# Two layers of a hybrid encoder trunk on eight cores: pairs of cores share 128 tokens, every projection in plain f32

**Trace summary.** How to read it: one execution, slowest core, us unless ns; L and a number is a source line. 1 busy time by engine, 2 the same in 40 slices (tenths; PEclk the granted TensorE clock), 3 DMA queues, 4 the chain that set the end, 5 groups by cost and what they waited for, 6 DMA issues and landing times.

```text
span 921.3 us, 11525 instructions; the slowest of 8 cores (919.1 to 921.3 us)
## 1 busy us (share of the span) xinstructions
PE 770.4 (84%) x4605; PEld 629.9 (68%) x4605; DVE 535.8 (58%) x1123; ACT 264.9 (29%) x435; POOL 0.2 (0%) x4
## 2 busy tenths in 40 slices
PE   4089998799899879999799987999899955777765
PEld 2089988799899879999688766887799511231321
DVE  0946554524489966552699988989689632410000
ACT  1121100000201034210787767877601130030100
POOL 0000000000000000000000000000000000000000
PEclk9589999999899979999799999999999988889999
DMA  9999999999999999999999999999999999999995
GB/s 278 331 332 334 328 329 339 335 333 336 336 336 334 332 332 333 334 328 332 333 336 338 330 334 336 337 334 332 333 334 335 330 334 335 335 339 331 338 336 197
DMA packets 42250, 303.10 MB, mean 329 GB/s; under 512 B 4691, under 2 KB 5076, under 8 KB 5590
## 3 DMA queue, kind: packets, MB, share of 16 engines
q1 hardware_dynamic: 41760, 301.22, 96.9%
q10 hardware_dynamic: 438, 1.16, 0.4%
HBM read 302.10 MB, written 0.26 MB: 328 GB/s over the span
## 4 chain that ended last, share of the span: by engine, by line
DMA 42%; PE 37%; DVE 16%; ACT 3%; issue 2%; SPq 0%; ACTq 0%; DVEq 0%
DMA ring<-stream_in 40%; PE bank L596 20%; PE bank L704 5%; DVE ada_buf L1358 5%; PE bank L705 4%; PE bank L706 4%; DVE ring_lo L1403 3%; DMA small<-small_in 2%; DVE conv_out L1591 2%; DVE odd_taps L1591 2%; PE bank L614 1%; ACT w_hi L1076 1%; PE bank L639 1%; DVE rms L1369 0%; ACT square L1066 0%
## 5 line engine op out<-in xcount | busy, mean ns | idle before, releaser
L596 PE MATMUL bank<-h,ring 128*128 128x128 f32 (+3 forms) x2176 | 308.0, 303 | 40.9 <-ACT h L1094 29.4
L596 PEld LDWEIGHTS bank<-h,ring 128*128 128x128 f32 x2176 | 300.9, 197 | 49.3 <-ACT h L1094 26.9
L1358 DVE SCALAR_TENSOR_TENSOR ada_buf<-ada_buf,cond 128x1024 f32<-128x1024 f32 x144 | 171.1, 1220 | 18.6 <-DMA ada_buf<-ada_in 18.6
L1403 DVE TENSOR_TENSOR ring_lo<-ring,w_hi 128x1024 fp32r<-128x1024 f32 x132 | 155.3, 1223 | 18.4 <-ACT w_hi L1076 17.8
L1076 ACT ACTIVATE w_hi<-ring 128x1024 fp32r<-128x1024 f32 x132 | 135.8, 1062 | 55.6 <-PE bank L704 28.4
L614 PE MATMUL bank<-ring,h 128*64 128x512 f32 (+2 forms) x384 | 76.5, 534 | 43.3 <-DMA ring<-stream_in 41.4
L614 PEld LDWEIGHTS bank<-ring,h 128*64 128x64 f32 x384 | 25.9, 141 | 89.2 <-DMA ring<-stream_in 55.5
L704 PE MATMUL bank<-w_hi,h_hi 128*128 128x512 f32 x192 | 74.8, 390 | 11.1 <-DVE h_lo L1392 6.5
L706 PE MATMUL bank<-ring_lo,h_hi 128*128 128x512 f32 x192 | 74.0, 386 | 0.0
L705 PE MATMUL bank<-w_hi,h_lo 128*128 128x512 f32 x192 | 74.0, 385 | 0.0
L596 PE MATMUL bank<-first_act,ring 128*128 128x192 f32 x352 | 59.4, 332 | 3.7 <-DMA ring<-stream_in 3.7
(11 more groups left out here) (204 smaller groups left out, 659.2 us busy)
## 6 DMA issues: line engine op xcount, KB each, us to landing
ring<-stream_in SPq DMA_DIRECT2D x214, 1024.0 KB, 32.8
ada_buf<-ada_in SPq DMA_DIRECT2D x72, 1024.0 KB, 30.0
ring<-stream_in SPq DMA_DIRECT2D x2, 512.0 KB, 31.4
x<-x_in ACTq DMA_DIRECT2D x1, 768.0 KB, 12.3
small<-small_in ACTq DMA_DIRECT2D x1, 290.5 KB, 19.3
out_x<-end_x SPq DMA_DIRECT2D x2, 128.0 KB, 1.7
mats<-ident_in ACTq DMA_DIRECT2D x1, 64.0 KB, 15.3
cond<-c_in ACTq DMA_DIRECT2D x1, 4.0 KB
```

What stands on the lines that cost most here:

```text
L596: mm = nc.tensor.matmul(out, ring[slot_at(b)][:, i, :], rhs, start=start, stop=stop)
L1358: V.scalar_tensor_tensor(w, w, 1.0, cond[:], ALU.mult, ALU.mult, accum_out=mods[:, i:i + 1]).then_inc(mod_cols.sem, 1)
L1403: V.tensor_tensor(ring_lo[slot_at(b)][:, i:i + HALF_BLOCK, :], ring[slot_at(b)][:, i:i + HALF_BLOCK, :], w_hi[g % HI_BUFS][:].bitcast(F32) ...
```

**Old kernel.**

| what | before |
|---|---|
| time, median of 3 | 913.3 us |
| span of the profiled execution, slowest core | 921.3 us (its cores 919.1 to 921.3) |
| TensorE matmul busy | 770.4 us (84%) |
| VectorE busy | 535.8 us (58%) |
| ScalarE busy | 264.9 us (29%) |
| read from HBM | 302.10 MB, 328 GB/s over the span |
| queue of the weight stream | 96.9% of 16 engines |
| mean granted TensorE clock, die 0 and die 1 | 0.936, 0.949 |

**Task.**

```python
for l in range(DEPTH):
    mod = (cond @ ada_w[l] + ada_b[l])            # 9 vectors of 1024: "conditioning"
    h = modulate(rmsnorm(x, ffn1_norm[l]), sh1, sc1)
    x = x + 0.5 * g1 * swiglu(h, ffn1_wi[l], ffn1_wo[l])
    h = modulate(rmsnorm(x, mix_norm[l]), sh2, sc2)
    proj = h @ w_in                                # 3840 columns: q k v, pool, conv, short conv
    merged = sum(sigmoid(h @ w_gate + b)[branch] * (branch_value @ branch_wo))   # 4 branches
    x = x + g2 * (merged @ w_o)
    h = modulate(rmsnorm(x, ffn2_norm[l]), sh3, sc3)
    x = x + 0.5 * g3 * swiglu(h, ffn2_wi[l], ffn2_wo[l])
```

**Patch.** Four groups of 128 tokens take the place of eight of 64, and two cores work on each group. Both compute everything up to the last FFN's second projection; of that one each core computes 4 of the 8 output tiles (the tiles and the channels of x are ordered so that one program serves both). With 128 tokens of its own and 128 before them a core works on 256, 192 or 128 columns, 160 or 224 where only the convolution's halo is needed. `split_ffn`, `first_ffn`, `tail_ffn`, `halves` and the fp32r parts go; one `ffn` with stationary f32 weights does all four FFNs. The branches are taken in another order, with the convolution branch last, and its taps for two of its four channel groups run between the other branches. The conditioning rows are reduced only during the start and the first three FFNs. The ring has 13 slots.

```diff
-T = 3 * CHUNK
+SHARE = 2
+OWN = SHARE * CHUNK
+T = OWN + 2 * CHUNK
+FIRST = (0, CHUNK)
 OUT = (CHUNK, 2 * CHUNK)
-NEAR = OUT[0]
-N = T - NEAR
+HALO = (32, 96)
+N = T - OUT[0]
+END_MS = range(0, DK, SHARE)
...
+START = tuple((FIRST[l], FIRST[l], OUT[l]) for l in range(LAYERS))
...
-SLOTS = 14
+SLOTS = 13
...
-BRANCHES = ("sc", "conv", "pool", "attn")
+BRANCHES = ("sc", "pool", "attn", "conv")
...
-ADA_STEPS = LAYERS * MODS * DK
+ADA_STEPS = (LAYERS * MODS - 1) * DK + len(END_MS)
...
-    spread("start", 0, 2, ADA_FIRST)
-    spread("units", 0, FK, 48)
+    spread("start", 0, 1, ADA_FIRST)
+    spread("units", 0, FK, 44)
     spread("out", 0, DK, 16)
-    spread("conv", 0, 4, 4)
-    spread("proj", 0, PROJ_PLACES, 14)
-    spread("branch", 0, 4 * DK, 20)
-    spread("ffn1", 0, FFN_HALVES, 6, at_once=ADA_BLOCK)
-    spread("conv", 1, 2, 4)
-    spread("proj", 1, PROJ_PLACES, 4)
-    spread("tail", 1, TAIL_PLACES, 12)
+    spread("units", 1, FK, 44)
+    spread("units", 2, FK, 20)
...
+            def ffn(l, f):
+                fi, s = 2 * l + f, 2 * f
+                t0 = START[l][s]
+                norm(l, s)
                 for n in range(FK):
...
+                    pair(l, s, (l, "ffn", f, n), t0, ffn_done, n == 0)
+                    if (fi, n) == (0, 2):
+                        spread_rows()
+                for j, _ in enumerate(out_tiles(l, s)):
+                    out = claim((l, "out", s, j))
                     for kk in range(FK):
...
+                        if j == 0:
+                            pe.wait_ge(act_ready.sem, act_ready(fi, kk))
+                        weigh(out[:, 0:T - t0], ffn_act[:, kk, 0:T - t0], kk == 0, kk == FK - 1,
+                              out_done if kk == FK - 1 else None)
...
             act.dma_start(cond[0:1, :], io["c"]).then_inc(cond_loaded.sem, 16)
+            act.dma_start(small[:], io["small"]).then_inc(small_loaded.sem, 16)
             act.dma_start(x[:], io["x"]).then_inc(x_loaded.sem, 16)
             act.dma_start(masks[0:1, :], io["masks"]).then_inc(masks_loaded.sem, 16)
             act.dma_start(angle_i[0:1, :], io["positions"]).then_inc(positions_loaded.sem, 16)
             act.dma_start(ident, io["ident"]).then_inc(ident_loaded.sem, 16)
-            act.dma_start(small[:], io["small"]).then_inc(small_loaded.sem, 16)
```

More of the change, by code:

```diff
@@ L165 @@
 ADA_AT = ada_schedule()
[L166 to L176, removed]
 def used_up(place):
-    kind, l, n = place
+    kind, f, n = place
     if kind == "start":
         return -BLOCK
+    begin = f // 2 * LAYER_TILES + f % 2 * (LAYER_TILES - FFN_TILES)
     if kind == "units":
[L185 to L194, removed]
+        return begin + (n + 1) * 2 * DK + 12
+    return begin + 2 * FK * DK + (n + 1) * FK + 6
 def load_order():
@@ L249, in trunk_program @@
         square = sb("square", [P, DK, T])
[L250 to L254, removed]
+        after = place[0]
+        place[0] = square_at
+        probs = sb("probs", [P, QT * CHUNKS[0], P])
+        assert place[0] <= after
+        place[0] = after
         rms = sb("rms", [P, T])
@@ L272, in trunk_program @@
         rope_tab = sb("rope_tab", [P, 2, T])
-        rows = sb("rows", [P, ROWS, 512])
         region = place[0]
-        w_hi = [sb(f"w_hi{i}", [P, HALF_BLOCK, P], F32R) for i in range(HI_BUFS)]
-        h_hi, h_lo = sb("h_hi", [P, DK, N], F32R), sb("h_lo", [P, DK, N], F32R)
-        act_hi, act_lo = sb("act_hi", [P, FK, N], F32R), sb("act_lo", [P, FK, N], F32R)
+        ffn_act = sb("ffn_act", [P, FK, T])
+        silu = [sb(f"silu{i}", [P, T]) for i in range(2)]
         region_end = place[0]
         place[0] = region
[L282 to L291, removed]
+        gate_at = place[0]
         conv_gate = sb("conv_gate", [P, 4, T])
         conv_a = [sb(f"conv_a{i}", [P, T]) for i in range(2)]
+        after = place[0]
+        place[0] = gate_at
+        probs_t = sb("probs_t", [P, QT * CHUNKS[0], P])
+        assert place[0] <= after
+        place[0] = after
         sc_c = [sb(f"sc_c{i}", [P, T]) for i in range(2)]
@@ new lines, in trunk_program, with pv_at, claimed, ffn_claims @@
+        PV = (((0, 2), (2, 3)), ((0, 2),))
+        def pv_at(l, n):
+            return sum(len(x) for x in PV[:l]) + n
+        claims = []
+        def claimed(key, signal, l, i=0):
+            claims.append((key, signal, signal(l, i)))
+        def ffn_claims(l, f):
+            s = 2 * f
+            claimed((l, "norm", s), rms_ready, l, s)
+            for n in range(FK):
+                claimed((l, "ffn", f, n), act_ready, 2 * l + f, n)
+                if (l, f, n) == (0, 0, 2):
+                    claimed(("positions",), positions_read, 0)
+                    for i in range(len(MASK_PARTS)):
+                        claimed(("masks", i), masks_ready, 0, i)
+            for j, _ in enumerate(out_tiles(l, s)):
+                claimed((l, "out", s, j), x_updated, l, s * DK + j)
@@ L431, in mixer_uses, with out_tiles, mixer_claims @@
+        def out_tiles(l, s):
+            return END_MS if (l, s) == (LAYERS - 1, 2) else range(DK)
+        def mixer_claims(l):
+            claimed((l, "norm", 1), rms_ready, l, 1)
             for i in range(4):
-                use((l, "ag", i), z_ready, l, i)
-            use((l, "kv"), kv_copied, l)
-            use((l, "q"), q_copied, l)
-            use((l, "cx", 0), s_ready, l, 0)
+                claimed((l, "ag", i), z_ready, l, i)
+            claimed((l, "kv"), kv_copied, l)
             for n in range(2):
-                use((l, "qk_sum", n), qk_root, l, n)
+                claimed((l, "q", n), q_copied, l, n)
+            claimed((l, "cx", 0), s_ready, l, 0)
+            for n in range(3):
+                claimed((l, "qk_sum", n), qk_root, l, n)
@@ new lines, in mixer_claims @@
+                    if (name, m) == ("pool", 5):
+                        for n in range(len(PV[l])):
+                            claimed((l, "pv", n), o_ready, 0, pv_at(l, n))
+                    if (name, m) == ("attn", 3):
+                        claimed((l, "ln", 0), xc_ready, l)
+                    if (name, m) == ("attn", 6):
+                        claimed((l, "ln", 1), ln_rms, l)
+                    claimed((l, name, m), gated if b else merged_ready, l, (b - 1 if b else 0) * DK + m)
@@ L530, in par_col @@
+            for m in range(DK):
+                claimed((l, "out", 1, m), x_updated, l, DK + m)
+        for i in range(2):
+            claimed(("cond", i), cond_ready, 0, i)
+        for l in range(LAYERS):
+            ffn_claims(l, 0)
+            mixer_claims(l)
+            ffn_claims(l, 1)
+        bank_of = {key: ps[n % 8] for n, (key, _, _) in enumerate(claims)}
         def par_col(l, name, i=0):
@@ L824, in mixer @@
                 out = claim((l, "v_turn"))
[L825 to L826 removed]
+                for c in range(CHUNKS[l]):
+                    at = first + c * CHUNK
+                    mm = nc.tensor.transpose(out[:, c * P:c * P + P], v[:, at:at + P], ident)
                 mm.then_inc(v_turned.sem, 1)
[L828 to L831 removed]
@@ L845, in mixer, with turn_probs, values @@
                     mm.then_inc(scores_done.sem, 1)
+            def turn_probs(l):
+                pe.wait_ge(probs_ready.sem, probs_ready(l))
+                for c in range(CHUNKS[l]):
+                    out = claim((l, "probs_turn", c))
+                    for i in range(QT):
+                        mm = nc.tensor.transpose(out[:, i * P:i * P + P], probs[:, c * QT + i, :], ident)
+                    mm.then_inc(probs_turned.sem, 1)
+            def values(l):
+                pe.wait_ge(v_copied.sem, v_copied(l))
+                for n, (first, end) in enumerate(PV[l]):
+                    out = claim((l, "pv", n))
+                    pe.wait_ge(probs_copied.sem, probs_copied(0, chunk_at(l, end - 1)))
+                    for c in range(first, end):
+                        at = (c - first) * QT * CHUNK
+                        for g in range(2):
+                            mm = nc.tensor.matmul(
+                                out[HD * g:HD * g + HD, at:at + QT * CHUNK].rearrange("p (i t) -> p i t", i=QT),
+                                v_tok[:, c, HD * g:HD * g + HD],
+                                probs_t[:, c * QT:(c + 1) * QT, CHUNK * g:CHUNK * g + CHUNK], start=True, stop=True)
+                    mm.then_inc(pv_done.sem, 1)
@@ L1097, in after_update @@
-            def after_update(l, s):
-                nl, ns = (l, s + 1) if s < 2 else (l + 1, 0)
-                if nl < LAYERS:
-                    if ns != 1 and (nl, ns // 2) in SPLIT:
-                        for half in range(HI_EARLY):
-                            hi(SPLIT[nl, ns // 2], half)
-                    for m in range(DK):
-                        squares(nl, ns, m)
-            def first_ffn():
-                norm(0, 0)
-                for n in range(FK):
-                    if n - 1 in ROW_AT:
-                        r = ROW_AT[n - 1]
```

(223 more changed lines are left out.)

1406 lines of the change are left out of this document (365 added, 1041 removed).

**Outcome.** Slower: a run takes 28.9% more time than it did.

The changed kernel takes 1178.03 us (median of 4 runs, 1176.98 to 1203.89), the kernel before 913.35 us on the same chip: a ratio of 1.289, 95% interval 1.2876 to 1.2913. That is 265 us slower, against a forecast of 1,172 us. Times here are medians of all executions of a kernel, while a ratio leaves out those in which the cores of one die ran at a lower granted clock than the others and took some per cent longer, as did the one of 1203.89 us.

A forecast was written before the change was run, and what follows sets the result against it. The prediction took the kernel before as bound by its weight stream, the changed one by TensorE's columns: tiles about 1,070 us, start 37, norms 45, other matmuls 25, end 4, span about 1,180, less 8: 1,172 us, range 1,148 to 1,200.

The forecast's parts named there:

- What bound the kernel before: Whole kernel before: bound by its weight stream, DMA engines 98 to 100% busy at 331 to 335 GB/s.
- What the change saves: Weight stream: 88 weight tiles of 64 KB and four conditioning rows of 512 KB fewer, 7.9 MB, about 24 us.
- The tile's price: TensorE weight tiles in plain f32: 223 ns at 128 columns, 333 at 192, about 440 at 256; sum about 1,070 us.
- TensorE's first weight tile at 37 us: Start: TensorE stands still until about 37 us, 48 before, as the small parameters now load second.
- Norms 45, other matmuls 25, end 4 us: Around the tiles: five norms at about 9 us, 45; attention, rotary and layer norm matmuls 25; the end 4.
- The timed run 8 us under the profiled span: Whole kernel: span about 1,180 us; timed runs lie 8 us below the profiled span, so 1,172.
- The strongest way to the other side: Whole kernel: TensorE hides added columns behind weight loads, the stream sets the pace, 889 us; chance of faster 0.01.

**Why the prediction was right.**

The forecast was 1,172 us, between 1,148 and 1,200; measured were 1,178. The mechanism was as forecast: the stream stops setting the pace, and TensorE's columns set it. That the number came within 6 us is in part luck, as its errors cancel. The main cause of the 265 us is TensorE's column count in plain f32. With two cores on the same 128 tokens a core's weight tiles meet 619,008 token columns in 3,352 tiles, where before (3,440 tiles) they met 415,232, a third less. The changed kernel pays 427, 373, 320.5, 267 and about 221 ns a tile for 256, 224, 192, 160 and 128 columns (224 and 160 worked out at 1.67 ns a column), together about 1,040 us, all on the path, while its stream of 294 MB at 335 GB/s would be through in 880. With no matmul wider than 128 columns but the first of each sum, and every byte and instruction kept, the kernel took 1,063 us where the changed one took 1,279 on the same chip. With 110 MB less to load, cores took 1172.0 and 1167.5 us, where cores of the changed kernel at the same clock took 1173.1 and 1168.0.

- **What bound the kernel before: the stream. Right.** The DMA engines were at 0.99 in five of six stages. The two middle FFNs took 113 and 107 us for 34.6 MB of weights each, at 334 GB/s; their fp32r products cost 210 ns for 512 columns (301 instructions in 63.2 busy us, in the row below). Three of them serve 4 tiles, so that is 158 ns a tile, under the 196 ns that the tile takes to load at 335 GB/s. A tile now costs 320.5 ns, and these stages 179 us each: 138 of the 254 us by which the profiled span grew.

```profile
455.00:520.00 65.00, 63.20 (x301) 51.31 (x300) 58.63 (x59) 51.23 (x56) 0.00 (x0) 1.00 0.99 335
```

- **What the change saves: 7.9 MB, 24 us of stream. Right in size** (302.1 MB to 294.5) and worth nothing, as the stream left the path.
- **The tile's price: 223, 333 and 440 ns at 128, 192 and 256 columns. The last two were too high.** They are 320.5 and 427. The 333 came from the busy time of one group, 51.4 us for 309 instructions, in a window at full clock. Why it is 4% too high was not settled: the group may be short of instructions, or share its time with the small matmuls between them. Instructions counted in a window that TensorE fills are the better measure. The sum of tiles is 1,040 us and not 1,070.
- **TensorE's first weight tile at 37 us. It came at 41.** The small parameters came earlier, as said (12.3 us from issue in place of 19.3), but then the 8 MB of conditioning rows set it: the last of them landed at 35.2 us.
- **Norms 45, other matmuls 25, end 4 us: too low by some 20 in all.** What is neither start nor weight tiles comes to 94 us (1,175 less 41 and 1,040). The norms were right: in the five of them 29 us pass between the first matmul of the norm and the first tile behind it, and the clock below 1, mostly after such gaps, costs about 15 us, an estimate from its shortfall summed over windows of 25 us. The small matmuls were busy for 26 us and the end took 2. What the forecast left out is attention's wait for its probabilities, 8.6 us; some 12 us more are not placed.
- **The timed run 8 us under the profiled span. Wrong sign:** it lay 3 us above it.

Forecast less measured, the terms were off by +30 (tiles), -4 (start), -20 (all the rest) and -11 us (timed run against span). They nearly cancel; the forecast hit more closely than its terms did.

**The strongest way to the other side**, TensorE hiding the added columns behind its weight loads, did not happen. The profile counts the weight loads busy for 25.0 of 25 us at 128 and at 192 columns and for 22.0 at 256, and the tile costs 220, 320.5 and 427 ns: it follows the columns. Below 128 it doesn't, as a tile of 64 columns at full clock cost 223 ns.

**How much of it is the sharing.** On one chip the kernel before took 923 us, the changed one 1,255 (the median of its two least disturbed executions), and the changed one without sharing, held at 128 columns or more, 1,030 (of its three). So about 225 of 332 us went with the sharing. The other 107 went with the rest of the change: plain f32 in place of the fp32r products and of the form in which 64 tokens are stationary, and with it the order of branches and the place of the conditioning rows, which were not undone by themselves. Nearer to full clock the division is much the same: in one execution without sharing, four cores were granted 0.968 to 0.974 and took 995 to 1,003 us, where the changed kernel's cores took 1,168 to 1,175 at 0.980 to 0.985 and those of the kernel before 919 to 921. That is some 170 of 254 us for the sharing. The two can't be had apart at will: without sharing, and with the matmuls of 64 columns left as they are, the kernel took 1,208 us, as the clock there fell to half. Plain f32 with the weights stationary is a poor form for 64 tokens, and that is what the kernel before avoided. There is no time for a kernel with a single fp32r product per tile. TensorE waits 1.1 us for the convolution branch, which now comes last.

**What to carry to other kernels.**

Price a matmul stage by its moving columns and a weight stream by its bytes, stage by stage, and compare the two: work shared so that fewer bytes are loaded only pays where TensorE has room, and here each core got half as many columns again to save 2.5% of the bytes. Take the price of a tile from a window that the engine fills, instructions over time, and never from the mean of overlapping ones. And don't count on a matmul with few columns being cheap: look at the granted clock of that stretch, behind its last gap above all, as doubling the columns made the last stage here nearly twice as fast.

**What the runs showed of the hardware.**

**A full engine at half clock.** Matmuls of 64 columns in plain f32 ran at first at full clock (2.4 GHz) and 223 ns a tile. TensorE then stood idle for 2.8 us, the clock fell to 0.50 (1.2 GHz), and a tile cost 420 ns to the end of the program, 367 us later, although TensorE was busy without a gap for nearly all of it. With their columns doubled, the same tiles came back from 0.52 to 1.00 within 6 us of a gap of 2.0 us and cost 221 ns. The chip is not the cause: on one and the same chip the last FFN ran at 0.50 on all eight cores with 64 columns and at 1.00 on all eight with 128. The Trainium skill, page TensorE: Matmul & The Clock Gate, section What's actually happening, ties the gate to how busy the engine has been lately. The profile called it busy in both cases, 25.00 of 25 us, at 0.50 with 64 columns and at 1.00 with 128.

**A third level, 0.81.** In windows of the later runs the clock stood at 0.81 and tiles of 192 columns cost 388 ns (129 instructions in 25 us) in place of 320.5. The same page of the Trainium skill, section Seeing it yourself, tells of a peak-current limiter that takes a whole die to 13/16 of the clock. The level agrees (0.8125), the extent doesn't: from 125 to 150 us of the changed kernel's later run cores 2, 3, 6 and 7 stood at 0.81 and cores 0, 1, 4 and 5, of the same two dies, at 1.00; without sharing it was cores 2 to 5. In these runs it went by pairs of cores. What brought it on was not settled: in the run of the result all eight cores stood at 1.00 in this window. A kernel bound by TensorE pays for it (1,178 to 1,255 us), one bound by the stream hardly does (913 to 923).
